# An RWKV pass whose output norm is spread over four steps of the loop

### What is the reference?

```python
    _, y = lax.scan(rwkv7_step, S0, xs)
    y = jnp.moveaxis(y, 0, 1)
    mean = jnp.mean(y, axis=-1, keepdims=True)
    var = jnp.mean(jnp.square(y - mean), axis=-1, keepdims=True)
    y = ((y - mean) * lax.rsqrt(var + RWKV_GN_EPS)).reshape(B, L, RWKV_DIM)
    y = y * lnx_w.astype(jnp.float32) + lnx_b.astype(jnp.float32)
    bonus = jnp.sum(r_h * k_h * r_k.astype(jnp.float32), axis=-1, keepdims=True) * v_h
    y = (y + bonus.reshape(B, L, RWKV_DIM)) * g.astype(jnp.float32)
```

### What does the change do?

A chunk's norm took two neighbouring steps (parts 0 and 1; steps 2 and 3 for the first chunk of a pair, 4 and 5 for the second). It takes four now (parts 0 to 3; steps 4 to 7 and 7 to 10). On ScalarE all parts stand behind the step's preparation pieces; on VectorE parts 0 and 3 stand ahead of them and part 2 behind; on PE part 0 opens the step. `yt` gets a second buffer, `gq` and `bon` a third. The drain at the end has eleven steps in place of eight.

```diff
-        STEPS += [(ALL_PAIRS[-1], None, k, []) for k in range(8)]
+        STEPS += [(ALL_PAIRS[-1], None, k, []) for k in range(PAIR_STEPS)]
...
-            return [(SBS[prev[0]][0] + c, j, k - 2 * j - 2) for j, c in enumerate(prev[3]) if k - 2 * j - 2 in (0, 1)]
+            return [(SBS[prev[0]][0] + c, prev[0], k - 3 * j - 4) for j, c in enumerate(prev[3]) if k - 3 * j - 4 in (0, 1, 2, 3)]
...
 # PE
+                for ch, tt, part in norm_steps(prev, k):
+                    if part == 0:
+                        norm_out(ch, tt, part)
                 if prev is not None and k == 0:
                     summands(prev, k)
...
-                for args in norm_steps(prev, k):
-                    norm_out(*args)
+                for ch, tt, part in norm_steps(prev, k):
+                    if part == 1:
+                        norm_out(ch, tt, part)
...
 # ScalarE
-                for args in norm_steps(prev, k):
-                    norm_out(*args)
                 for t, i in pieces:
                     prep(t, i)
+                for args in norm_steps(prev, k):
+                    norm_out(*args)
...
 # VectorE, output to yt
-                    if ch > HALO_CH:
-                        q.wait_ge(*y_c[ch - 1])
-                    e_y.done(e.tensor_copy(out=yt, in_=ringR["y", ch][:, :, 0:256])._wait_ge(*p_y[ch]), ch)
+                    if ch > HALO_CH + 1:
+                        q.wait_ge(*y_c[ch - 2])
+                    e_y.done(e.tensor_copy(out=yt[ch % 2], in_=ringR["y", ch][:, :, 0:256])._wait_ge(*p_y[ch]), ch)
...
 # VectorE, norm_out: part 0 centres; part 2 scales by the root, weight and bias; part 3 adds the bonus and gates
-                else:
+                elif part == 2:
                     y_n.done(e.tensor_tensor(out=yc, in0=yc, in1=ysq, op=ALU.mult)._wait_ge(*y_rs[ch]), ch)
...
+                elif part == 3:
...
-                for args in norm_steps(prev, k):
-                    norm_out(*args)
+                for ch, tt, part in norm_steps(prev, k):
+                    if part in (0, 3):
+                        norm_out(ch, tt, part)
...
                 for n, (t, i) in enumerate(pieces):
                     prep(t, i)
                     if second_early(prev, k) and n == 0:
                         half(prev, k + 1)
+                for ch, tt, part in norm_steps(prev, k):
+                    if part == 2:
+                        norm_out(ch, tt, part)
```

More of the change, by code:

```diff
@@ L177, in build_program @@
     yrw = alloc(es_y)("yrw", [128, NY, 4, 128], BF16)
-    alloc(es_y)("ypad", [128, 17408 - NY * 1024], mybir.dt.uint8)
+    gq0 = alloc(es_y)("gq0", [128, 4, 256], BF16)
+    bon0 = alloc(es_y)("bon0", [128, 4, 256], BF16)
+    yt1 = alloc(es_y)("yt1", [128, 2, 256])
+    alloc(es_y)("ypad", [128, 17408 - NY * 1024 - 3 * 2048], mybir.dt.uint8)
     es_a = contextlib.ExitStack()
@@ L236, in build_program @@
     Rt = [At[p][:, :, 256:512] for p in range(2)]
-    bon = [Bt[p][:, :, 256:512] for p in range(2)]
-    gq = [Kt[p][:, :, 256:512] for p in range(2)]
+    bon = [bon0] + [Bt[p][:, :, 256:512] for p in range(2)]
+    gq = [gq0] + [Kt[p][:, :, 256:512] for p in range(2)]
     RbT = [[Vt[p][:, 2 * c:2 * c + 2, 256:512] for c in range(2)] for p in range(2)]
@@ L245, in build_program @@
     GT = sb("GT", [128, 2, 256], BF16)
-    yt, yc, ysq = rn_all[:, :, 256:512], ep_all[:, :, 256:512], kf_all[:, :, 256:512]
+    yt = [rn_all[:, :, 256:512], yt1[:, :, :]]
+    yc, ysq = ep_all[:, :, 256:512], kf_all[:, :, 256:512]
     gtf = tmp_all[:, :, 257:513]
@@ L532, in second_early, with third @@
             return prev is not None and is_full(prev[0]) and k % 2 == 0 and k < 2 * len(prev[3])
+        def third(t):
+            return (t - FULL_SB) % 3
         def norm_steps(prev, k):
@@ L768, in state, with norm_out @@
                     p_y.done(ins, ch)
-            def norm_out(ch, x, part):
+            def norm_out(ch, t, part):
                 if part == 0:
@@ L773, in norm_out @@
                     b = ringR.take(q, ("mu", ch), (y_c, ch))
-                    p_mu.done(e.matmul(b[:, :], bones[:, :], yt, start=True, stop=True), ch)
-                else:
+                    p_mu.done(e.matmul(b[:, :], bones[:, :], yt[ch % 2], start=True, stop=True), ch)
+                elif part == 1:
                     q.wait_ge(*y_sq[ch])
@@ L857, in prep @@
                     hp = (i - 12) // 2
-                    if t - 2 >= FULL_SB:
-                        q.wait_ge(*y_o[SBS[t - 2][0] + SBS[t - 2][1] - 1])
-                    ins = e.activation(out=gq[p][:, hp, 0:W], in_=ringR["gq", t, hp][:, 0:W], func=AF.Copy)
+                    if t - 3 >= FULL_SB:
+                        q.wait_ge(*y_o[SBS[t - 3][0] + SBS[t - 3][1] - 1])
+                    ins = e.activation(out=gq[third(t)][:, hp, 0:W], in_=ringR["gq", t, hp][:, 0:W], func=AF.Copy)
                     s_gq.done(ins._wait_ge(*p_gq[t, hp]), (t, hp))
@@ L933, in rwkv_act @@
                     delta(pr, k)
+                for t, i in pieces:
+                    prep(t, i)
                 for args in norm_steps(prev, k):
                     norm_out(*args)
-                for t, i in pieces:
-                    prep(t, i)
             pass_end(e, q, "act", 0)
@@ L1014, in prep @@
                     hp = {14: 0, 16: 1, 18: 2, 19: 3}[i]
-                    ins = e.tensor_tensor(out=bon[p][:, hp, 0:W], in0=ringR["bon", t, hp][:, 0:W], in1=Vf[:, hp, 0:W], op=ALU.mult)
+                    ins = e.tensor_tensor(out=bon[third(t)][:, hp, 0:W], in0=ringR["bon", t, hp][:, 0:W], in1=Vf[:, hp, 0:W], op=ALU.mult)
                     d_bon.done(ins._wait_ge(*p_bon[t, hp]), (t, hp))
@@ L1071, in half, with norm_out @@
                 e_S.done(e.tensor_copy(out=Sst[(u + 1) % 3][:, :], in_=ringR["A", u // 2][:, k % 2, 0:256])._wait_ge(*p_S[u]), u)
-            def norm_out(ch, x, part):
-                t = next(t for t in range(NSB) if SBS[t][0] <= ch < SBS[t][0] + SBS[t][1])
-                p, c = t % 2, ch - SBS[t][0]
+            def norm_out(ch, t, part):
+                c = ch - SBS[t][0]
+                y4 = yc.rearrange("p s (h t) -> p s h t", h=4)
                 if part == 0:
@@ L1079, in norm_out @@
                         q.wait_ge(*y_o[ch - 1])
-                    y_c.done(e.scalar_tensor_tensor(out=yc, in0=two(ringR["mu", ch]), scalar=-1.0 / 64, in1=yt, op0=ALU.mult, op1=ALU.add)._wait_ge(*p_mu[ch]), ch)
-                else:
+                    y_c.done(e.scalar_tensor_tensor(out=yc, in0=two(ringR["mu", ch]), scalar=-1.0 / 64, in1=yt[ch % 2], op0=ALU.mult, op1=ALU.add)._wait_ge(*p_mu[ch]), ch)
+                elif part == 2:
                     y_n.done(e.tensor_tensor(out=yc, in0=yc, in1=ysq, op=ALU.mult)._wait_ge(*y_rs[ch]), ch)
                     q.wait_ge(*y_n[ch])
-                    y4 = yc.rearrange("p s (h t) -> p s h t", h=4)
                     for hp in range(4):
@@ L1087, in norm_out @@
                         y_a.done(e.tensor_scalar(out=yh, in0=yh, scalar1=pc[:, LW + hp:LW + hp + 1], scalar2=pc[:, LB + hp:LB + hp + 1], op0=ALU.mult, op1=ALU.add), (ch, hp, 0))
-                    y_a.done(e.tensor_tensor(out=y4, in0=y4, in1=quads(bon[p][:, :, c * 128:(c + 1) * 128]), op=ALU.add)._wait_ge(*y_a[ch, 3, 0]), (ch, 1))
+                elif part == 3:
+                    y_a.done(e.tensor_tensor(out=y4, in0=y4, in1=quads(bon[third(t)][:, :, c * 128:(c + 1) * 128]), op=ALU.add)._wait_ge(*y_a[ch, 3, 0]), (ch, 1))
                     ci = ch - HALO_CH
@@ L1091, in norm_out @@
                         q.wait_ge(*st_y[ci % NY][ci - NY])
-                    y_o.done(e.tensor_tensor(out=quads(yrw[:, ci % NY, :, :]), in0=y4, in1=quads(gq[p][:, :, c * 128:(c + 1) * 128]), op=ALU.mult)._wait_ge(*y_a[ch, 1]), ch)
+                    y_o.done(e.tensor_tensor(out=quads(yrw[:, ci % NY, :, :]), in0=y4, in1=quads(gq[third(t)][:, :, c * 128:(c + 1) * 128]), op=ALU.mult)._wait_ge(*y_a[ch, 1]), ch)
             e.memset(carry[0][:, :], 0.0)
```

### What did one profiled run look like?

One profiled execution on the slowest core, in us unless ns is written; L12 is line 12 of the kernel. 1 busy time (PEld: TensorE's weight loads), 2 busy tenths in 40 slices (PEclk: granted clock), 3 DMA queues, 4 the chain that ended last, 5 costly groups with the idle time before them and its releaser, 6 DMA issues.

```text
span 2217.0 us, 76758 instructions; the slowest of 8 cores (2177.8 to 2217.0 us)
## 1 busy us (share of the span) xinstructions
PE 1646.1 (74%) x33028; PEld 1074.0 (48%) x33028; DVE 1337.5 (60%) x2030; ACT 1381.9 (62%) x2407; POOL 613.9 (28%) x1009
## 2 busy tenths in 40 slices
PE   0577688787787787787787777766626863979998
PEld 0345555555555555555556665555413431434553
DVE  1565865856766767757757676677523432773754
ACT  2677776877777777777777776656326422553632
POOL 0331331331322322322323222122012384501221
PEclk9787887787797788787798888877658885989999
DMA  5101101001001001001000000000090387902011
GB/s 166 48 22 40 39 5 41 27 16 41 22 22 41 22 22 41 22 22 41 10 34 22 22 22 7 24 5 7 10 292 1 74 123 137 182 10 95 10 58 38
DMA packets 55022, 104.47 MB, mean 47 GB/s; under 512 B 6608, under 2 KB 32720, under 8 KB 54672
## 3 DMA queue, kind: packets, MB, share of 16 engines
q1 hardware_dynamic: 24144, 79.47, 10.4%
q0 software_dynamic: 30528, 19.90, 6.7%
HBM read 107.44 MB, written 11.80 MB: 54 GB/s over the span
## 4 chain that ended last, share of the span: by engine, by line
PE 39%; ACT 21%; DVE 20%; issue 11%; POOL 5%; DMA 3%; SPq 1%; ACTq 0%; POOLq 0%; DVEq 0%
PE pall L568 14%; PE pall L604 9%; PE pall L1818 4%; POOL wu L1297 2%; ACT NL L904 2%; ACT xsq L828 2%; PE pall L626 2%; DVE t L1010 2%; POOL actT L2000 2%; PE pall L579 2%; PE pall L1328 2%; DVE TT L1035 2%; DVE clb L992 1%; DVE At L1008 1%; ACT hd L1871 1%
## 5 line engine op out<-in xcount | busy, mean ns | idle before, releaser
L568 PE MATMUL pall<-uT,w_in_bf 128*128 128x512 bf16 (+2 forms) x1568 | 330.2, 369 | 5.3 <-DVE S L1071 3.5
L904 ACT ACTIVATE NL<-pall 128x1024 bf16<-128x1024 f32 x260 | 251.5, 1019 | 26.4 <-PE pall L604 25.9
L604 PE MATMUL pall<-NL 64*64 64x64 bf16 (+1 forms) x9360 | 215.3, 203 | 59.1 <-ACT NL L904 24.0
L604 PEld LDWEIGHTS pall<-NL 64*64 64x64 bf16 x9360 | 195.5, 120 | 122.3 <-issue 121.2
L568 PEld LDWEIGHTS pall<-uT,w_in_bf 128*128 128x128 bf16 x1568 | 157.4, 105 | 153.4 <-issue 56.7
L1035 DVE TENSOR_TENSOR TT<-pall,TT 128x496 bf16<-128x496 f32 (+4 forms) x325 | 177.7, 580 | 77.4 <-PE pall L604 75.8
L848 ACT ACTIVATE tmp<-pall,pc 128x512 f32<-128x512 f32 (+2 forms) x196 | 118.2, 609 | 156.2 <-PE pall L568 155.2
L1145 POOL COPY carry<-tmp 128x1 f32<-128x1 f32 x196 | 36.3, 185 | 623.3 <-ACT tmp L848 622.9
L1806 PE MATMUL pall<-u2T,wu 128*128 128x384 bf16 (+1 forms) x1056 | 199.7, 351 | 1.7 <-ACT u2T L1859 1.7
L1176 POOL TENSOR_TENSOR TT<-NL,eye 128x512 bf16<-128x512 bf16 x65 | 74.9, 1153 | 302.2 <-DVE NL L1024 302.2
L1806 PEld LDWEIGHTS pall<-u2T,wu 128*128 128x128 bf16 x1056 | 104.0, 99 | 95.0 <-issue 12.0
(11 more groups left out here) (239 smaller groups left out, 3928.5 us busy)
## 6 DMA issues: line engine op xcount, KB each, us to landing
xb<-xl SPq DMA_DIRECT2D x65, 512.0 KB, 4.1
wu<-w_up POOLq DMA_DIRECT2D x176, 64.0 KB, 3.5
hb<-hmid SPq DMA_DIRECT2D x20, 512.0 KB, 3.5
xbc<-xl SPq DMA_DIRECT2D x11, 512.0 KB, 17.6
w_dn_bf<-w_down POOLq DMA_DIRECT2D x22, 256.0 KB, 16.5
hmid<-xrc SPq DMA_DIRECT2D x10, 512.0 KB, 4.3
out<-hb SPq DMA_DIRECT2D x10, 512.0 KB, 2.6
kbuf<-w_in SPq DMA_DIRECT2D x4, 896.0 KB, 5.8
```

Source lines behind the costliest of these rows:

```text
L568: ins = e.matmul(b[:, 0:W], w_in[:, dk, cc * 128:(cc + 1) * 128], uT[:, dk, 0:W], start=(dk == 0), stop=(dk == 7))
L604: ins = e.matmul(b[sub64(s), to], left[(sub64(s),) + lcol(h)], right[(sub64(s),) + at], start=True, stop=True)
L904: ins = e.activation(out=NL[x][n][:, :, :, :].rearrange("p f z c -> p z f c"), in_=ringR["LN", ch, lev].rearrange("p z (f c) -> p z f c", ...
```

### How fast was the old version?

| what | us |
|---|---|
| median of three runs (2211.48 to 2221.83) | 2216.05 |
| the profiled execution, its own time | 2218.59 |
| its span on the slowest core (core 3) | 2217.0 |
| spans of cores 0, 1, 2 | 2185.7, 2190.6, 2190.1 |
| spans of cores 4, 5, 6, 7 | 2177.8, 2195.1, 2201.1, 2214.9 |
| busy on core 3: PE, VectorE, ScalarE, GpSimd | 1646.1, 1337.5, 1381.9, 613.9 |

### What did the forecast say?

Core 3's 2217.0 us span was taken as the bound, its engines waiting on each other in order; 17 plus 2 less 1.5, some 17 us, gave 2199 us, stated as 2200 us, range 2184 to 2214 us.

### Did it help?

The kernel now needs 0.64% more time.

The changed kernel takes 2232.7 us (median of nine runs), the kernel before 2216.05 us. The ratio is 1.0064, with a 95% interval of 1.0047 to 1.008: slower by over 0.5%, where the prediction was 2200 us and 0.62 for faster. (Executions in which a die ran at a lower granted clock are left out of every ratio, mean of spans and single time here, while a median holds all of them.)

The account below looks back on a forecast made before the run.

Parts of the forecast that it names:

- core 3 and its partner core 7: Cores spanning 2217.0 and 2214.9 us; core 3 sets the time and normalises only ten chunks, five pairs.
- VectorE's wait of 5.91 us for ScalarE's inverse root: In old step 3, before the next level of the triangular inverse; waits total 16.7 us in four chunks, 4.2 a chunk.
- table loads: ScalarE's 1.28 us load for the norm's logarithm among the preparation's sigmoids, six in all; the saving lies inside the waits.
- the net gain of 5.6 us a pair: For pairs with preparation: 8.4 us of waits less 2.8 us given back; 17 us in three pairs.
- up to 8.4 us of waits gone: Waits claimed to go per pair with preparation, as the square and roots leave the steps where VectorE uses them.
- The give-back: A third of the gain, 2.8 us a pair, as about 3.3 us of VectorE a chunk move to steps 6 to 10.
- The drain was put at 1.5 us: Behind the loop: first mean product moved behind the second chunk's output, costing some 1.5 us after 2.00 us taken out.
- The pair without preparation: A pair normalised with no next preparation beside it; claimed to gain perhaps 2 us.
- the way to the other side: Old waits hid under projections; moved work lengthens steps 6 to 10 of three pairs by half: 2226 us; slower, chance 0.06.

### Why was the prediction wrong?

The main cause is the norm's new place and order in the loop. With the loop put back as it was, and only the new buffers and the new order in the steps behind the loop kept, the kernel took 1.0 times the time before (0.9964 to 1.0035); with all of the change it took 1.0064 (1.0047 to 1.008). A period of the loop (one pair of normalised chunks) took 2.1 us more on average over the 58 periods of the eight cores, 71.0 in place of 68.9 us. Of these 2.1 us, 1.4 went when PE's product for the mean was put back behind the pieces of the inverse. On the two slowest cores the drain, the steps behind the loop, took 4.3 and 5.2 us more.

Point by point:

- The prediction took core 3 and its partner core 7 to set the end, with only ten normalised chunks each. That held: with 2230.2 and 2225.4 us they have the longest spans after the change too. (It counted five other cores between 2177.8 and 2201.1 us; there are six.)
- It said that VectorE's wait of 5.91 us for ScalarE's inverse root would go, and table loads with it. Both are seen in the trace: the wait is gone in that place, and the loads before the norm's logarithm fell from six to three. The Trainium skill (ScalarE: Activation LUTs, section "What ACT_TABLE_LOAD costs") gives about 1283 ns for a load, which the trace shows to the nanosecond, and a drain of about 1380 ns beside it. No such gap is seen in the kernel before: a load began at 1364.29 us where the copy ahead of it had ended at 1364.27 us, and the logarithm behind it began at 1365.58 us.
- The step that failed was the net gain of 5.6 us a pair: up to 8.4 us of waits gone, a third of it given back. A wait that leaves one place is gained only if it doesn't come back in another. Steps 1 to 5 of one pair on core 3 did get 9.0 us shorter, but 7.2 us of this is VectorE's work that left them; its idle time there fell by 1.9 us, from 16.3 to 14.5 us. Steps 6 to 10 got 11.1 us longer, 7.4 us by work and 3.7 us by new idle time (5.3 to 9.0 us). Over the pair VectorE's idle time was 21.65 us and became 23.46 us, with 51.09 and 51.35 us of work. So the pair took 2.1 us more (74.81 in place of 72.74 us).
- The give-back was reckoned as a share of the gain, 2.8 us a pair, as if the old place had idle time to give and the new one to take. Of the moved work a third was priced, the scaling by weight and bias (2.2 us of VectorE a pair), and it was on the chain of waits in its old place already: without it the kernel before lost 2.9 us a period, and the changed one 2.1 us. To move such work gains nothing by itself; what decides is what it meets. In step 7 VectorE had been busy 4.82 of 4.89 us, and with the new pieces steps 6 and 7 took 19.06 us in place of 13.51 us.
- PE's and ScalarE's parts of the norm stood at nothing in the prediction's sum for the loop. The mean product at the head of a step, ahead of the inverse, cost 1.4 us a period: with it behind the inverse the full-chunk stretches of the eight cores (each from ScalarE's copy of TU for the first normalised chunk to that for the last) fell from 4118.7 to 4038.6 us in sum. The variance product, 2.07 us at the 1.2 GHz level, and the roots stood in step 8 ahead of the next preparation, and VectorE was idle 2.99 us in steps 8 and 9, where it had been idle 1.37 us. With the norm begun two steps earlier, and the mean behind the inverse, a period took 1.9 us less than with the mean behind it alone, and 1.1 us less than before the change. So the place costs; that it is the variance product and the roots that make it cost is argued and not shown.
- The drain was put at 1.5 us and measured 4.3 and 5.2 us. The sum took the mean product's 2.00 us out from before the second chunk's output and counted them as won. But the first chunk's norm, which had run beside the second chunk's state, came wholly behind it: its last operation began at 1604.14 us, not 1599.84 us, and the second chunk's norm needs the first one's buffer, so that its last operation follows 8.43 us later in both kernels. With the old order put back there alone, the drain was 25.8 and 25.7 us.
- The pair without preparation was to gain 2 us and gained nothing: from ScalarE's copy of the tile TU in step 9 of the pair before to the same copy in its own step 9, core 3 took 46.2 us before the change and 47.2 us after, core 7 44.2 and 49.1 us.
- As the way to the other side the prediction named 2226 us: the old waits were cover, and the moved work lengthens steps 6 to 10. It gave 0.06 to a loss of over 0.5%. That way is what happened, and by more than it said: VectorE's idle time in steps 1 to 5 fell by only 1.9 us of the 8.4, and steps 6 to 10 got 11.1 us longer. What stands behind the idle time that stayed in steps 1 to 5 wasn't tested.

The path from the loop to the time of the slowest core stays in part open. The two cores lost 13.2 and 10.5 us in the profiles. The loop's full-chunk stretch and the drain make 6.5 and 9.2 us of this, but on core 3 the chunks ahead of that stretch took 2.2 us less, so that its last copy of TU came no later than before. What is left on core 3 is in the MLP pass, 350.0 us after and 340.8 us before (core 7: 343.5 and 340.3 us). Most of that belongs to this one execution: the granted clock in that pass was 0.90 in place of 0.93, and two other kernels with the norm in the change's steps took 343.6 and 343.9 us there at 0.93 and 0.94. Yet the ratio of 1.0064, 14 us, rests on many executions, and with only the drain's old order put back two still took 2224.8 and 2227.45 us. So the loss hangs on the loop's part of the change, as putting the loop back shows; how more of it reaches the end of cores 3 and 7 than their stretches show wasn't found.

### What carries over to other kernels?

In a loop of engines that wait on each other in order, a wait in one place is not time to be won: take the busy and idle time of the engine over a whole period, and ask which steps have idle time to receive the work. Here step 7 had 0.07 us. Leaving out 1 us of work in its old place first, and finding that the period shortens by all of it, shows that the work is on the chain there, so that moving it wins nothing unless it meets idle time in its new place. Price the other engines' share of the moved work as well: here PE's product for the mean, ahead of the inverse, was 1.4 of the 2.1 us a period. And a product that takes a PSUM bank early keeps it from whatever comes eight takes later in a ring of eight, until the engine that reads it comes round to it.

### What did the runs show that was not expected?

- The longest new wait was not the cause. With the mean product behind the inverse, PE's wait ahead of the last level fell from 6.61 us (for a PSUM bank) to 4.01 us (for VectorE's level before), and VectorE's step 7 took 7.01 us, as it had taken 7.03 us.
- The same 2.2 us of VectorE's work was worth 2.9 us a period in its old place and 2.1 us in its new one.
- Twenty table loads fewer on core 0, 25.7 us of ScalarE's time, went with a full-chunk stretch 21.5 us longer (775.8 and 797.3 us).
- In one pair of core 3 the granted clock rose from 0.91 to 1.00 in steps 4 and 5 and from 0.66 to 0.78 in steps 8 and 9, and fell from 0.76 to 0.50 in step 10 and the next 0. PE was busy 83% of steps 1 to 3, where it had been 70%, and 53% of step 7, where it had been 66%. Step 7 was near the 1.2 GHz level in both kernels (0.54 and 0.50), and the second chunk's variance product, now placed there, took 2.07 us.
